# A mixture of experts whose turns follow the router's counts

### What does this kernel compute?

```python
s = sigmoid(t @ w_router + b_router)            # (384, 16)
# the best of 4 groups of experts by the sum of its two highest scores, then the two best in it
combine = gates of the two chosen experts, 0 elsewhere
for e in range(16):
    he = silu(t @ w_gate[e]) * (t @ w_up[e])    # 1024 -> 512
    out = out + combine[:, e:e + 1] * (he @ w_down[e])   # 512 -> 1024
```

### What does the change do?

Experts 0 to 2 keep turns 0 to 2. Experts 3 to 15 take turns 3 to 15 in order of falling token counts. What was indexed by the expert's number from there on is indexed by the turn.

`route` computes a key per expert, 16 times its count plus a constant (`C_KEY`, 16 further columns of the constants) that puts experts 0 to 2 first and breaks ties. From comparisons of all pairs of keys (`ahead`, 128x16x16) it gets each expert's turn (O_POS) and the number of further tiles ahead of it (O_BASE), and from the turns a permutation (`takes`), the expert of each turn (`eidi`, sets `order_ready`) and the further tiles of each turn (`nxi`, sets `nx_ready`). `ranks_in_order` brings the ranks into the order of turns (`rkq`), between `take_pair(1)` and `hot_pair(1)`. `rows` takes turn and base from O_POS and O_BASE in place of a prefix sum. SyncE's loop becomes straight code: from turn 3 on each turn loads its expert's number from `eidi` into a register and takes the source addresses from it; the waits on buffers are the same, by turn. One more wait, for `order_ready`, stands ahead of turn 3. ScalarE waits for `y_cleared` in layer 0 only.

```diff
+    c[:, C_KEY:C_KEY + E] = np.where(np.arange(E) < DEEP, 1e5 - 1e4 * np.arange(E), E - 1 - np.arange(E))
...
-            def expert(l, e, par, before):
+            def expert(l, i, before):
+                e = i
+                if i >= DEEP:
+                    e = sp.value_load(eidi[0:1, i:i + 1], min_val=0, max_val=E - 1)
                 for m, w in enumerate((t_["w_gate"], t_["w_up"], t_["w_down"])):
-                    src = w[l, bass.ds(e, 1)]
+                    src = w[l, e:e + 1] if i < DEEP else w[l, bass.ds(e, 1)]
                     sp.wait_ge(*before(m))
...
-                def three_before(e):
-                    return lambda m: at("gu_main" if m < 2 else "down_main", l, e + (1 - DEEP))
-
-                with sp.Fori(1, (E - 1) // 3) as i:
-                    for r in range(3):
-                        expert(l, 3 * i + r, r, three_before(3 * i + r))
-                for e in range(3 * ((E - 1) // 3), E):
-                    expert(l, e, e % DEEP, three_before(e))
+                sp.wait_ge(*at("order_ready", l, 1))
+                for i in range(DEEP, E):
+                    expert(l, i, lambda m: at("gu_main" if m < 2 else "down_main", l, i + (1 - DEEP)))
...
-                hot_pair(l, 0)
-                dve.memset(pref, 0.0)
+                hot_pair(l, 0, rkm)
+                sq = [P, E, E]
+                key, nxe = R(O_KEY, E), R(O_NXE, E)
+                dve.scalar_tensor_tensor(key, cnt, float(E), cf[:, C_KEY:C_KEY + E], ALU.mult, ALU.add)
...
-                link(dve.tensor_reduce(pref[:, 16:32], c16, X, ALU.add))
-                dve.tensor_copy(nxi[:], pref[:, 16:32]).then_inc(S("nx_ready"), 1)
+                link(dve.tensor_reduce(nxe, c16, X, ALU.add))
+
+                link(dve.tensor_tensor(ahead, key.unsqueeze(1).to_broadcast(sq), key.unsqueeze(2).to_broadcast(sq), ALU.is_gt))
+                link(dve.tensor_reduce(R(O_POS, E), ahead, X, ALU.add))
+                link(dve.tensor_tensor(ahead, ahead, nxe.unsqueeze(1).to_broadcast(sq), ALU.mult))
+                link(dve.tensor_reduce(R(O_BASE, E), ahead, X, ALU.add))
+
+                link(dve.tensor_tensor(takes, R(O_POS, E).unsqueeze(1).to_broadcast(sq),
+                                       cf[:, C_IOTA:C_IOTA + E].unsqueeze(2).to_broadcast(sq), ALU.is_equal))
+                link(dve.tensor_tensor(ahead, takes, cf[:, C_IOTA:C_IOTA + E].unsqueeze(1).to_broadcast(sq), ALU.mult))
+                link(dve.tensor_reduce(key, ahead, X, ALU.add))
+                dve.tensor_copy(eidi[:], key).then_inc(S("order_ready"), 1)
+                link(dve.tensor_tensor(ahead, takes, nxe.unsqueeze(1).to_broadcast(sq), ALU.mult))
+                link(dve.tensor_reduce(key, ahead, X, ALU.add))
+                dve.tensor_copy(nxi[:], key).then_inc(S("nx_ready"), 1)
+
+            def ranks_in_order(l):
+
+                sq = [P, E, E]
+                by_expert = rkm[:].rearrange("p (e t) -> p e t", t=NT)
+                by_turn = rkq[:].rearrange("p (i t) -> p i t", t=NT)
+                for t in range(NT):
+                    link(dve.tensor_tensor(ahead, takes, by_expert[:, :, t].unsqueeze(1).to_broadcast(sq), ALU.mult))
+                    link(dve.tensor_reduce(by_turn[:, :, t], ahead, X, ALU.add))
...
-                link(dve.tensor_scalar(cc, cc, -1.0, float(E), ALU.mult, ALU.add))
-                for n, step in enumerate((1, 2, 4, 8)):
-                    a, b = 32 * (n % 2), 32 * ((n + 1) % 2)
-                    link(dve.tensor_tensor(pref[:, b + 16:b + 32], pref[:, a + 16:a + 32],
-                                           pref[:, a + 16 - step:a + 32 - step], ALU.add))
-                dve.wait_ge(*at("nx_ready", l, 1))
-                link(dve.tensor_tensor(pref[:, 16:32], pref[:, 16:32], nxi[:], ALU.subtract))
...
-                    link(dve.tensor_tensor(t3(cand, 3), t3(o, 3), pref[:, 16:32].unsqueeze(1).to_broadcast([P, 3, E]), ALU.mult))
-                    link(dve.tensor_reduce(bs[:, 3 * k:3 * k + 3], t3(cand, 3), X, ALU.add))
+                    for row, of in ((bs, O_BASE), (cc, O_POS)):
+                        link(dve.tensor_tensor(t3(cand, 3), t3(o, 3), R(of, E).unsqueeze(1).to_broadcast([P, 3, E]), ALU.mult))
+                        link(dve.tensor_reduce(row[:, 3 * k:3 * k + 3], t3(cand, 3), X, ALU.add))
...
                 take_pair(1)
-                hot_pair(l, 1)
+                ranks_in_order(l)
+                hot_pair(l, 1, rkq)
...
-                act.wait_ge(S("y_cleared"), 16)
                 HALVES = 32
-
+                if l == 0:
+                    act.wait_ge(S("y_cleared"), 16)
```

More of the change, by code:

```diff
@@ L34 @@
 C_TOK = C_IOTA + CAP
-C_N = C_TOK + NT
+C_KEY = C_TOK + NT
+C_N = C_KEY + E
 def shape_constants():
@@ L87, in hybrid_step_kernel @@
                      sq_attn=3, sq_ffn=3, ld_rows=80, ld_gate_ffn=32, h_ready=3, hr_turned=6, hr_dve=3,
-                     hr_act=3, logits=3, lg_ready=1, sig_ready=1, oh_ready=1, ranks=1, nx_ready=1, ranks_ready=1, rows_ready=1,
+                     hr_act=3, logits=3, lg_ready=1, sig_ready=1, oh_ready=1, ranks=1, nx_ready=1, order_ready=1, ranks_ready=1, rows_ready=1,
                      x_moe=3, y_main=E + 1, y_stored=1, y_stored0=16 * E, y_stored1=16 * E, ld_y0=32, ld_y1=32,
@@ L135, in hybrid_step_kernel @@
         idxi = sb("idxi", [P, E // 2], I32)
+        eidi = sb("eidi", [P, E], I32)
         rkm = sb("rkm", [P, E * NT])
-        rkp = sb("rkp", [P, 2 * NT])
+        rkq = sb("rkq", [P, E * NT])
         rkx = sb("rkx", [P, NT])
@@ L195, in R @@
             return rt[:, a:a + n]
+        O_KEY, O_NXE, O_POS, O_BASE = 720, 736, 752, 768
+        ahead, takes = (work[:, W_S + 256 * i:W_S + 256 * (i + 1)].rearrange("p (a b) -> p a b", a=E) for i in range(2))
         def plan():
@@ L266, in expert @@
                     sp.wait_ge(*before(m))
+                    to, sem = wE[i % DEEP][:, m, :], w_ready[3 * (i % DEEP) + m]
                     if m < 2:
-                        sp.dma_start(wE[par][:, m, :],
-                                     src.rearrange("a (p k) n -> (a p) (k n)", k=KC)).then_inc(w_ready[3 * par + m], 16)
-                    else:
-                        sp.dma_start(wE[par][:, m, :].rearrange("p (q n) -> p q n", q=4),
-                                     src.rearrange("a (q p) n -> p (a q) n", p=P)).then_inc(w_ready[3 * par + m], 16)
+                        sp.dma_start(to, src.rearrange("a (p k) n -> (a p) (k n)", k=KC)).then_inc(sem, 16)
+                    else:
+                        sp.dma_start(to.rearrange("p (q n) -> p q n", q=4),
+                                     src.rearrange("a (q p) n -> p (a q) n", p=P)).then_inc(sem, 16)
@@ L274, in experts @@
             def experts(l):
-                expert(l, 0, 0, lambda m: freed[m])
-                expert(l, 1, 1, lambda m: freed[3 + m])
-                expert(l, 2, 2, lambda m: at("logits", l, NT))
-                def three_before(e):
-                    return lambda m: at("gu_main" if m < 2 else "down_main", l, e + (1 - DEEP))
-                with sp.Fori(1, (E - 1) // 3) as i:
-                    for r in range(3):
-                        expert(l, 3 * i + r, r, three_before(3 * i + r))
@@ L286, in experts @@
-                for e in range(3 * ((E - 1) // 3), E):
-                    expert(l, e, e % DEEP, three_before(e))
+                expert(l, 0, lambda m: freed[m])
+                expert(l, 1, lambda m: freed[3 + m])
+                expert(l, 2, lambda m: at("logits", l, NT))
+                sp.wait_ge(*at("order_ready", l, 1))
+                for i in range(DEEP, E):
+                    expert(l, i, lambda m: at("gu_main" if m < 2 else "down_main", l, i + (1 - DEEP)))
                 for s in range(NSLOT):
@@ L1027, in one_hot, with hot_pair @@
                                          ranks.unsqueeze(3).to_broadcast(out.shape), ALU.is_equal)
-            def hot_pair(l, i):
+            def hot_pair(l, i, ranks):
                 one_hot(hotp.rearrange("p t (e n) -> p e t n", e=2),
-                        rkm[:, 2 * NT * i:2 * NT * (i + 1)].rearrange("p (e t) -> p e t", e=2)).then_inc(S("one_hot_main"), 1)
+                        ranks[:, 2 * NT * i:2 * NT * (i + 1)].rearrange("p (e t) -> p e t", e=2)).then_inc(S("one_hot_main"), 1)
             def route(l):
@@ L1047, in route @@
                 rr, bs, jj, tl = R(464, 6), R(470, 6), R(476, 6), R(482, 6)
-                pref = R(490, 64)
                 cmp_ = R(556, 80)
@@ L1109, in rows @@
                 rr, bs, jj, tl = R(464, 6), R(470, 6), R(476, 6), R(482, 6)
-                pref, cmp_ = R(490, 64), R(556, 80)
+                cmp_ = R(556, 80)
                 thr = cf[:, C_THR:C_THR + 5]
@@ L1182, in expert @@
                     with dve.If(nx > 0):
-                        dve.tensor_copy(rkx[:], rkm[:, NT * e:NT * (e + 1)]).then_inc(tile_sem("rank_more", l), 1)
```

(3 more changed lines are left out.)

### Where does the old version spend its time?

The page is one execution under the profiler, slowest core; times in us unless marked ns, Lnnn a source line. Parts: engine busy times, 40 slices in busy tenths (PEclk is TensorE's granted clock), DMA queues, the critical chain, the costliest instruction groups (busy, mean ns, idle before and its releaser), DMA issues.

```text
span 1186.7 us, 13548 instructions
## 1 busy us (share of the span) xinstructions
PE 950.0 (80%) x5348; PEld 476.7 (40%) x5348; DVE 321.5 (27%) x786; ACT 211.4 (18%) x554; POOL 64.8 (5%) x94
## 2 busy tenths in 40 slices
PE   1599899997898778788279998778959987789850
PEld 1344778645433333233044445554443333233310
DVE  1205544244311111011231122882542111011105
ACT  2202444112000000000220003771110000000002
POOL 2100010100000000000200000001000000000020
PEclk9799999987998999899779999789959988899985
DMA  9792999927999999970594100003499999999632
GB/s 280 257 334 71 374 397 386 354 95 270 419 421 423 420 420 423 425 320 18 176 388 155 42 0 36 1 1 125 145 418 400 413 423 423 422 422 408 258 112 109
DMA packets 81987, 325.88 MB, mean 275 GB/s; under 512 B 5660, under 2 KB 5932, under 8 KB 73708
## 3 DMA queue, kind: packets, MB, share of 16 engines
q1 hardware_dynamic: 65440, 280.89, 59.7%
q0 software_dynamic: 10704, 34.40, 8.2%
q10 hardware_dynamic: 5760, 9.44, 2.4%
HBM read 306.26 MB, written 18.55 MB: 274 GB/s over the span
## 4 chain that ended last, share of the span: by engine, by line
PE 63%; DMA 20%; DVE 9%; issue 2%; ACT 2%; SPq 2%; POOL 1%; DVEq 0%; ACTq 0%; POOLq 0%
PE PS L521 23%; PE PS L714 16%; DMA ring<-in_w_up_dram 14%; PE PS L734 7%; PE PS L499 3%; PE PS L601 3%; PE PS L568 2%; PE PS L583 2%; DMA ring<-in_w_mod_dram 2%; SPq L260 1%; PE PS L668 1%; DMA work<-y_scratch,rti 1%; PE PS L645 1%; PE PS L693 1%; DMA modsb<-h_scratch,idxi 1%
## 5 line engine op out<-in xcount | busy, mean ns | idle before, releaser
L521 PE MATMUL PS<-ring,work 128*128 128x512 f32 x624 | 278.7, 609 | 9.8 <-ACT work L1316 9.8
L714 PE MATMUL PS<-ring,gate_bc 128*64 128x512 f32 x704 | 169.1, 635 | 41.0 <-DMA ring<-in_w_up_dram 33.2
L521 PEld LDWEIGHTS PS<-ring,work 128*128 128x128 f32 x624 | 121.6, 196 | 162.5 <-issue 162.5
L714 PEld LDWEIGHTS PS<-ring,gate_bc 128*64 128x64 f32 x704 | 58.5, 146 | 137.4 <-issue 130.1
L1171 DVE TENSOR_TENSOR gate_bc<-gate_bc,PS 128x256 f32<-128x256 f32 x36 | 15.2, 421 | 323.0 <-ACT gate_bc L1444 323.0
L714 PE MATMUL PS<-work,gate_bc 128*64 128x512 f32 x320 | 76.8, 635 | 15.8 <-DMA work<-in_w_up_dram 13.5
L734 PE MATMUL PS<-ring,work 128*64 128x512 f32 x368 | 83.7, 595 | 1.7 <-DVE work L1176 1.1
L1444 ACT ACTIVATE gate_bc<-PS 128x256 f32<-128x256 f32 x36 | 13.8, 383 | 372.2 <-PE PS L714 372.2
L499 PE MATMUL PS<-ring,cs 128*32 128x128 f32 x1536 | 51.1, 288 | 33.8 <-DMA ring<-in_w_mod_dram 30.0
L499 PEld LDWEIGHTS PS<-ring,cs 128*32 128x32 f32 x1536 | 43.7, 116 | 39.2 <-DMA ring<-in_w_mod_dram 30.8
L714 PEld LDWEIGHTS PS<-work,gate_bc 128*64 128x64 f32 x320 | 26.8, 146 | 60.7 <-issue 57.9
(11 more groups left out here) (206 smaller groups left out, 782.8 us busy)
## 6 DMA issues: line engine op xcount, KB each, us to landing
ring<-in_w_mod_dram SPq DMA_DIRECT2D x24, 2048.0 KB, 20.6
ring<-in_w_gate_dram SPq DMA_DIRECT2D x22, 2048.0 KB, 25.5
ring<-in_w_up_dram SPq DMA_DIRECT2D x22, 2048.0 KB, 30.1
ring<-in_w_down_dram SPq DMA_DIRECT2D x22, 2048.0 KB, 22.9
work<-in_w_gate_dram SPq DMA_DIRECT2D x10, 2048.0 KB, 25.1
work<-in_w_up_dram SPq DMA_DIRECT2D x10, 2048.0 KB
work<-in_w_down_dram SPq DMA_DIRECT2D x10, 2048.0 KB, 25.3
ring<-in_w_qkv_b_dram SPq DMA_DIRECT2D x6, 2048.0 KB, 20.6
```

Source lines behind the costliest of these rows:

```text
L521: mm = pe.matmul(PS[:, 2 * t, :], lhs[:, k, P * t:P * (t + 1)], ring[:, s, 512 * k:512 * (k + 1)], start=(k == 0), stop=(k == KC - 1))
L714: mm = pe.matmul(PS[64 * g:64 * g + 64, 4 * b + 1, :], xTx[:, k, :] if b else xTp[:, k, CAP * (e % 2):CAP * (e % 2 + 1)], w[:, 0:2, 512 * ...
```

### How long did it take before?

| | us |
|---|---|
| median of 3 runs (1184.92 to 1187.65) | 1185.03 |
| profiled execution | 1188.54 |
| its span on the core | 1186.7 |
| TensorE busy | 950.0 (80%) |
| VectorE busy | 321.5 (27%) |
| ScalarE busy | 211.4 (18%) |
| GpSimd busy | 64.8 (5%) |

### What was expected?

The prediction took the weight stream, limited by three buffers, and further tiles late in the layers as the bound; -7.8 + 6.8 + 2.6 = +1.6 us on 1185.03 gave about 1187 us, 8-in-10 range 1177 to 1196.

### What happened to the run time?

The kernel needs nearly the same time, 0.46% more.

The changed kernel is a little slower: 1190.68 us median (6 runs, 1186.85 to 1192.97) against 1184.97 (6 runs, 1181.31 to 1187.65), a ratio of 1.0046 with a 95% interval of [1.0023, 1.0068], 5.7 us. The time lies in the stated range, but outside the 0.3% that I held likeliest: the forecast was 1187 us and no difference. The interval is clear of no difference; its lower end is under 0.3%.

What follows compares the result with a forecast made beforehand.

Steps and rivals of the forecast that it cites:

- The mechanism: Further tiles in turns 3 and 4 empty the weight stream twice per layer; layer 0 gains 7.8 us, layer 1 loses 6.8.
- The edits in route, the register loads and the straight code: Order computation and SyncE's changed issue: hidden behind other work; register loads uncovered only at restarts would cost 1.6 us a layer.
- The cast of nx_ready: End of the order work in route: moves from 293.77 to 298 to 299.3, ahead of VectorE's next work at 300.77.
- The second further tile: Ahead of gate_up 4 in layer 0: 19.69 us, putting gate_up 4 at 387.4 and the issue of down 6 at 398.9.
- From the issue of down 6 to gate_up 15: Layer 0's unbroken stream: 3.25 us plus 27 matrices at 5.45 us, from 398.9 to 549.3; layer 1 uses 5.40 us.
- the restart: Stream starting again after running empty: adds 3.25 us, taken from layer 0's loads up 1 to up 5.
- Gate_up 15's clock: Gate_up 15 after a matrix wait in both layers: between 0 and 2.6 us each, taken as 2.6 for both.
- Turns 0 to 2: First three turns of the expert phase: taken as before, with turn_h of 2 ending at 336.73 in layer 0.
- the tiles vanish under the stream: Rival: nothing stalls, up 15 lands 32 and 19 us before gate_up 15's old starts; about 1135 us; chance 0.05.
- The faster stream: Rival: after the restart the stream runs at 430 in place of 421 GB/s, 3.1 us per layer; 1178 us; chance 0.12.
- The late order: Rival: slower 128x256 operations push nx_ready past 300.8, delaying TensorE's chain and both restarts; +3 us, 1190 us; chance 0.05.
- The rival of the lower clock: Gate_up 15 runs slow in both layers, 2.6 us each: +4.2, 1189 us, or some 1191; chance 0.28.

Runs made afterwards that it cites:

- natural: The changed kernel with the counts' weight in the key 0 in place of 16, so turns run in the experts' own order: 1183.92 us, ratio 0.9996.
- turns 6 and 11: The changed kernel with a rank-to-turn table putting the two highest counts of experts 3 to 15 in these turns: 1139.22 us, ratio 0.9608.

### Why was the prediction right or wrong?

**The mechanism was right.** The stream has two holes in each layer and none later, at the places stated once the 3.7 us by which this execution started its experts sooner are added; the second is some 16 us long in place of 13. Layer 0 gains and layer 1 loses. The edits in route, the register loads and the straight code cost nothing that can be measured where the stream runs on (`natural`, 0.9996). The cast of nx_ready ended 3.5 us ahead of the next work on VectorE, where I had left 1.5 to 2.8; 0.8 us of that is that pick_pair ran 8.34 us in this execution and 7.56 in the one before.

**Two sizes were off, by 4 us in all.** The forecast's sum was +1.6, the measured one +5.7. The terms, each from one execution:

- *The second further tile* was taken at 19.69 us. It took 21.38 in both layers (363.66 to 385.04 and 944.10 to 965.48), since its pick ran 4.49 us and not 2.80. That is +1.65 and +1.60 on the way from turn_h 2 to the issue of down 6. It is in part the luck of the execution: with falling order in layer 0 alone the same pick took 2.79 us, and the tile 19.68 (367.05 to 386.73).
- *From the issue of down 6 to gate_up 15* the forecast had 150.4 us in layer 0 and 150.2 in layer 1. It took 151.6 (396.49 to 548.07) and 152.4 (976.93 to 1129.34): +1.2 and +2.2. What was mis-sized is the restart. The first nine matrices, up to up 9, took 54.00 us in layer 0 (396.49 to 450.49) and 53.47 in layer 1 (976.93 to 1030.40), which is 5.0 and 4.9 more than nine times 5.45 and 5.40, in place of 3.25. The 18 after them took 0.5 less and 0.5 more than forecast. The 3.25 came from a start at which SyncE issued five loads in 2 us (287.68 to 289.65); here it issued three and the next only at 407.31. The register load ahead of gate 7 may be a part of it: gate 7 went out 1.16 us behind down 6, where the same step before took 0.65 (361.06 to 361.71). No run takes these apart, and the cause of the longer restart stays open.
- *Gate_up 15's clock* was taken at 2.6 us for both layers; it ran 7.09 us in layer 0 and 8.78 in layer 1, 1.7 in all: -0.9.
- *Turns 0 to 2* were taken as unchanged; they were 0.3 us shorter in layer 0 and 1.2 in layer 1, where the profile of before has one slow gate_up (8.78 us in turn 1). With the three above: 1.6 + 3.3 + 3.3 - 0.9 - 1.5 = 5.8, against 5.7 measured.

So gate_up 15 came 5.3 us earlier in layer 0, not 7.8, and 9.3 later in layer 1, not 6.8. Between two terms of opposite sign a small common error decides the sign of the sum: the tile and the restart erred the same way in both layers, and the other two terms gave back only 2.4 us. The range held that. What came is "slower", which had 0.33; no difference, which had 0.50, did not.

**The rivals.** That the tiles vanish under the stream was given 0.05 for this order and did not happen, but its price, 1135 us, is the time of turns 6 and 11 within 4 us: it was the right price for another order. The faster stream did not come (420 GB/s from 398 to 540 us). The late order did not come. The rival of the lower clock wanted gate_up 15 slow in both layers; it was slow in layer 1 alone, by 1.7 us, and the second pick of each layer, which the rival does not name, ran 1.7 us longer. That its 1189 to 1191 us holds the measured time is in part luck.

### What carries over to other kernels?

Sorting work by cost puts the costly pieces side by side, and where a producer may run only a few buffers ahead that opens a hole in its stream. Read how many loads are in the queue at a turn, and how many turns the consumer needs to make up one long piece, and spread the long pieces by that. Here a piece is 19.2 us and a turn makes up 16.4 - 12.3 us (TensorE took 24.66 us for two turns, 403.90 to 428.56, in the kernel with turns 6 and 11), so it takes between four and five turns. As far as these runs go, the first piece should not come before the consumer waits for the producer (turn 5 left a small hole, turn 6 none), and the last not later than can be made up before the end. The table 6 and 11 fits two overloaded experts a layer; which table fits other counts was not tried.

### What did the runs show of the hardware?

The same pick of a further tile, twelve matmul records, took 2.79 to 2.80 us in some places and 4.12 to 4.49 in others, with the same instructions before it: 4.49 as the second pick of both layers of the changed kernel, 2.79 in the run with falling order in layer 0 alone. Over the nine profiles that have further tiles, none of the 18 picks after 1.64 to 2.03 us of idle was slow, and 9 of the 18 after 2.16 to 2.17 us were. In the changed kernel the granted clock from 365 to 371 us, around a slow one, was 0.72, between its two levels of 1.2 and 2.4 GHz.

Gate_ups show the same. Gate_up 15 ran 7.09 us after a wait of 2.45 us in layer 0 and 8.78 after one of 3.12 in layer 1; but in the kernel before, turn 12 ran 7.09 us after 2.94 of waiting (476.63) and turn 11 ran 8.79 after 2.37 (460.23). So the length of the wait alone does not decide at these lengths; what does stays open.

A stream of 2 MB loads that had run empty took 5.0 and 4.9 us longer over its first nine matrices than the stream of the kernel before took for nine without a break. The 54.00 us that the nine took in layer 0 came again as 53.98 in the run with falling order in that layer alone.
